# Gated products kept 2112 and 2064 bytes apart in SBUF, in place of 2048, in a two-block float32 transformer kernel

## The chip, the cores and the metric

The kernel runs on one core of a Trainium2 chip. The metric is the device time of one execution in microseconds (us); before the change it is 2239.21 us, the median of three runs (2238.70 to 2240.01).

## What is computed

Two transformer blocks follow each other on a sequence of 256 tokens with 2048 features, all in float32. The first block mixes tokens by differential attention and a sparse attention with three branches, the second by window attention and a gated recurrence. Each ends in a feed-forward part, and only these two parts matter here:

```python
# first block: D_FF = 5632
h = rms_norm(x, pre_ffn_norm[l])
u = causal_dwconv(h @ w_up[l], conv_w[l], conv_b[l])
gate, up = jnp.split(u, 2, axis=-1)
y = (jax.nn.gelu(gate, approximate=True) * up) @ w_down[l]
x = x + rms_norm(y, post_ffn_norm[l])
```

The second block has D_FF_2 = 8192, and its gated product is `max(u, 0) * u`, from one up projection, with no convolution. In the kernel the products that go into `w_down` are called gT1 in the first block and gT2 in the second.

## The kernel before, in words

**Float32 by three matmuls.** Every weight and every activation is held as a high part (rounded to the matmul's float32r) and a low part (what the rounding left). A product is high times high, high times low and low times high, summed in PSUM. So each weight tile of 1024 columns per partition is read by a DMA into one of 8 slots of `stage`, ACT copies it to `whi` (4 slots), and DVE writes `stage - whi` to `wlo` (4 slots). TensorE waits for the semaphore `lo_done`, multiplies, and gives the slots back through `tile_used`.

**The order of the work.** There are four GEMMs per block: the input projection, the output projection, the up projection and the down projection. The last two are split in halves, which run as up a, down a, up b, down b. An up stage (`feat`, lines 2024 and 2028 on TensorE) has the weights stationary and the activations `actu` moving. A down stage (`tok`) has the gated products stationary and the weights `whi` and `wlo` moving. The output projection of the second block (`out2`) runs the same `tok` code with `act2` as its stationary operand. The down stages have 12 tiles by 4 column blocks (down1a), 10 by 4 (down1b), and 16 by 4 twice (down2a, down2b). A tile holds two chunks of 128 features, and each chunk takes three matmuls for each of the two token halves. That is 12 matmuls a tile, so 576 + 480 + 768 + 768 = 2592 in the four down stages.

**One chunk of a down stage** (lines 1908 to 1913 of the kernel before):

```python
def chunk(o, lhs, k, s, c, t, ends):
    h, l = whi[:, s, c * NW:(c + 1) * NW], wlo[:, s, c * NW:(c + 1) * NW]
    ah, al = lhs[:, k, t * P:(t + 1) * P], lhs[:, k, S + t * P:S + (t + 1) * P]
    nc.tensor.matmul(o, ah, h, start=k == 0, stop=False)
    nc.tensor.matmul(o, ah, l, start=False, stop=False)
    return nc.tensor.matmul(o, al, h, start=False, stop=ends and c == TC - 1)
```

`lhs` is gT1 or gT2, `[128, chunks, 512]`: a chunk has 256 high values and then 256 low ones, 2048 bytes in all, and the chunks lie back to back. Each matmul loads 128 values per partition of it as weights, which is 512 bytes in one run, and streams 512 columns of `whi` or `wlo`.

**Who writes the gated products.** Inside the loop of an up stage, ACT writes the high parts of a block of features (line 818, two chunks at a time in the first block and four in the second) and DVE the low parts (line 1268). In both, the chunk's number comes from the loop's register. The products wait in `post` until then. In the first block `pre`, 4 rows of 258 values, holds the up projection ahead of the convolution: DVE fills it (lines 1234 and 1238), and ACT and DVE read it shifted by 0, 1 and 2 values (lines 805 and 1249). In the second block the same two DVE lines write to `lowsum`, 4 rows of 256 values without a gap (`lowsum` and `post` are parts of the tensor `grow`, under whose name the trace shows them). TensorE begins a down stage before the last block of products is there, and waits for it (semaphore `g_lo`) at the last tile of the stage's first column block in block one, and at the last but one in block two.

**Another pair of layouts.** In the first block's attention line 2238 loads the second token half of the values as weights, from `VS` (rows of 256 values) or from `VWG` (rows of 280, allocated right behind `VS`). Each load takes 128 values per partition, as in a down stage.

**Memory.** All tensors are placed by a stack. The feed-forward tensors are the last on it: the place of the activations, `yacc`, and then gT1 followed by `pre`; gT2 takes the place of these two in the second block, and nothing lies behind it. Waits are all written by hand on named semaphores and none of them depends on an address.

Of the kernel before, what the change touches and what calls it, by code (L numbers as in the profile page):

```python
# [9 lines left out]
F32R = mybir.dt.float32r  # L10
# [6 lines left out]
P = 128  # L17
D = 2048
S = 256
# [184 lines left out]
def build(nc, w, out, scratch, roots):  # L204
# [10 lines left out]
    with ctx:  # L215
        def sb(name, shape, dt=F32, on=ctx):
            return on.enter_context(nc.sbuf_tensor(name, shape, dt))

        cols = sb("cols", [P, 96])  # L220
        convT = sb("convT", [P, 4, 2 * F1 // P])
        stat = sb("stat", [P, 2, 16])
# [94 lines left out]
        ffn = ExitStack()  # L317
        sb("act_place", [P, KC * 2 * S + 1728 // 4], F32R, ffn)
        yacc = sb("yacc", [P, TT, D], F32, ffn)
        both = ExitStack()  # L320
        gT1 = sb("gT1", [P, 24, 2 * S], F32R, both)
        pre = sb("pre", [P, 4, S + 2], F32, both)
        both.close()
        gT2 = sb("gT2", [P, 32, 2 * S], F32R, ffn)
        ffn.close()
        lowsum = grow[:, 0:4 * S].rearrange("p (a s) -> p a s", a=4)
        post = grow[:, 4 * S:8 * S].rearrange("p (a s) -> p a s", a=4)
# [2242 lines left out]
```

How the kernel before makes its waits and increments, by code:

```python
        def then(eng, name, ins):  # L333
            ln[name] += 1
            ins.then_inc(ev("self_" + name), 1)
            eng.wait_ge(ev("self_" + name), ln[name])
# [154 lines left out]
        @block.sync  # L492
# [2 lines left out]
            def tile_in(slot, n, src, dst):  # L495
                sp.wait_ge(ev("lo_done"), n + 1)
                sp.dma_start(dst, src).then_inc(ev(f"landed{slot}"), 16)
# [55 lines left out]
                chunks = TC if kind == "tok" else FC  # L553
                src = w["w_in_2"][0][chunks * j * P:chunks * (j + 1) * P, col:col + wd]
                tile_in(n % STAGES, G["in2"].first + n, src.rearrange("(c p) n -> p c n", p=P),
                        stage[:, n % STAGES, 0:chunks * wd].rearrange("p (c n) -> p c n", c=chunks))
            tok("out2")
            feat("up2a")
            tok("down2a")
            feat("up2b")
            tok("down2b")
            for k in range(PIECES):
                sp.wait_ge(ev("resid"), 3 * PIECES + k + 1)
                t, at = (0, slice(1024 * k, 1024 * k + 1024)) if k < 2 else (1, slice(512 * (k - 2), 512 * (k - 1)))
                sp.dma_start(out[0, t * P:(t + 1) * P, at], x[:, t, at]).then_inc(ev("stored"), 16)
            sp.wait_ge(ev("stored"), 16 * PIECES)
# [2 lines left out]
        @block.gpsimd  # L569
# [18 lines left out]
            pool.dma_start(keepc[:, 0, :, :], w["cmp_keep"]).then_inc(ev("keep_in"), 16)  # L588
            pool.dma_start(keepc[:, 1, :, :], w["cmp_drop"]).then_inc(ev("keep_in"), 16)
            pool.wait_ge(ev("constants_set"), 1)
```

## Time and profile before

| | us |
|---|---|
| median of three runs (lowest, highest) | 2239.21 (2238.70, 2240.01) |
| the profiled execution: from its first to its last instruction | 2235.6 |
| median less that span | 3.6 |
| TensorE busy in it | 2215.5 |
| VectorE (DVE) busy in it | 1416.2 |
| ScalarE (ACT) busy in it | 1118.0 |

The profile describes one execution; its time outside the span isn't listed, so the span is the profiled execution's own time and the 3.6 us are what the median of the runs has on top. In the profile PE is TensorE's matmuls and PEld its weight loads, which overlap the matmuls. A matmul's row gives the time from its start to its modelled end, so the matmuls overlap each other and their durations can't be added; how fast they go is read from their number in a stretch of time.

### The profile page before, as it was taken

What the parts mean: (1) busy time and instruction counts of PE and PEld (TensorE: products, weight loads), DVE (VectorE), ACT (ScalarE), POOL (GpSimd) and SP (SyncE); (2) the same over time, 40 slices, a digit from 0 to 9 for tenths busy, and PEclk for the clock granted to TensorE, in tenths of its full rate; (3) what the DMA queues carried; (4) which work ended last, traced back from release to release, by engine and by line L of the source; (5) the groups of instructions that cost most, each with busy time, mean ns of one, the idle gap of its engine ahead of it and who ended that gap; (6) DMA issues with size and microseconds to landing.
All of it is one profiled execution on the core that took longest, in us unless ns stands there. A gap on an engine that the chain in (4) does not pass through costs nothing.

```text
span 2235.6 us, 34152 instructions
## 1 busy us (share of the span) xinstructions
PE 2215.5 (99%) x12721; PEld 1891.4 (85%) x12721; DVE 1416.2 (63%) x1827; ACT 1118.0 (50%) x1567; POOL 65.7 (3%) x95
## 2 busy tenths in 40 slices
PE   8999999999999999999999999999999999999998
PEld 7888888888888888888888888888888888888887
DVE  6466685677776447777566786657666444666545
ACT  5454464555555445555454554545444444444443
POOL 5100000000000000000000000000000000000000
PEclk9999999999999999999999999999999999999999
DMA  9954455566566666666657455566666666666663
GB/s 291 317 180 133 132 167 181 162 190 205 178 201 195 190 194 189 187 188 200 209 147 206 142 162 160 180 195 167 196 191 193 191 196 190 191 192 188 214 192 112
DMA packets 321663, 418.84 MB, mean 187 GB/s; under 512 B 13566, under 2 KB 233048, under 8 KB 320788
## 3 DMA queue, kind: packets, MB, share of 16 engines
q1 hardware_dynamic: 316548, 398.81, 58.3%
q0 software_dynamic: 4720, 16.49, 2.5%
q10 hardware_dynamic: 288, 2.10, 0.3%
q8 instruction: 69, 1.13, 0.2%
q14 instruction: 38, 0.31, 0.0%
HBM read 414.85 MB, written 2.49 MB: 187 GB/s over the span
## 4 chain that ended last, share of the span: by engine, by line
PE 95%; DVE 2%; DMA 1%; issue 1%; ACT 1%; POOL 0%; POOLq 0%; DVEq 0%; SPq 0%; ACTq 0%
PE PS L2024 25%; PE PS L2028 13%; PE PS L1912 10%; PE PS L1911 10%; PE PS L1913 10%; PE PS L2097 5%; PE PS L2368 3%; PE PS L2100 2%; PE PS L2113 2%; PE PS L2115 2%; PE PS L2114 2%; PE PS L2371 2%; PE PS L2381 1%; PE PS L2383 1%; PE PS L2382 1%
## 5 line engine op out<-in xcount | busy, mean ns | idle before, releaser
L2024 PE MATMUL PS<-actu,whi 128*128 128x512 f32 x2432 | 755.6, 392 | 0.0
L2028 PEld LDWEIGHTS PS<-actu,wlo 128*128 128x128 f32 x2432 | 457.1, 188 | 99.9
L1226 DVE TENSOR_TENSOR wlo<-stage,whi 128x1024 fp32r<-128x1024 f32 x296 | 360.4, 1223 | 216.5 <-ACT whi L790 216.2
L1198 DVE TENSOR_TENSOR wlo<-stage,whi 128x1024 fp32r<-128x1024 f32 x245 | 298.9, 1225 | 301.2 <-ACT whi L732 301.2
L2028 PE MATMUL PS<-actu,wlo 128*128 128x256 f32 x2432 | 480.0, 279 | 0.0
L790 ACT ACTIVATE whi<-stage 128x1024 fp32r<-128x1024 f32 x296 | 311.4, 1057 | 304.9 <-PE PS L2028 291.6
L732 ACT ACTIVATE whi<-stage 128x1024 fp32r<-128x1024 f32 x245 | 258.7, 1060 | 344.6 <-PE PS L1913 321.4
L2024 PEld LDWEIGHTS PS<-actu,whi 128*128 128x128 f32 x2432 | 368.4, 188 | 0.6 <-issue 0.4
L1913 PE MATMUL PS<-whi,gT 128*128 128x512 f32 x864 | 336.4, 389 | 0.0
L1912 PE MATMUL PS<-wlo,gT 128*128 128x512 f32 x864 | 336.4, 389 | 0.0
L1911 PE MATMUL PS<-whi,gT 128*128 128x512 f32 x864 | 336.4, 389 | 0.0
L1629 DVE TENSOR_TENSOR wlo<-stage,whi 128x1024 fp32r<-128x1024 f32 (+2 forms) x125 | 145.3, 1166 | 109.0 <-ACT whi L983 108.7
L983 ACT ACTIVATE whi<-stage 128x1024 fp32r<-128x1024 f32 (+2 forms) x125 | 125.8, 1010 | 150.0 <-PE PS L2100 79.8
L1911 PEld LDWEIGHTS PS<-whi,gT 128*128 128x128 f32 x864 | 162.3, 188 | 33.8
L1913 PEld LDWEIGHTS PS<-whi,gT 128*128 128x128 f32 x864 | 162.2, 188 | 33.6
L1912 PEld LDWEIGHTS PS<-wlo,gT 128*128 128x128 f32 x864 | 162.2, 188 | 33.2
L2097 PE MATMUL PS<-act,whi 128*128 128x512 f32 x512 | 164.5, 403 | 0.0
L1837 DVE TENSOR_TENSOR wlo<-stage,whi 128x1024 fp32r<-128x1024 f32 (+1 forms) x86 | 102.9, 1204 | 62.4 <-ACT whi L1134 61.8
L1134 ACT ACTIVATE whi<-stage 128x1024 fp32r<-128x1024 f32 (+1 forms) x86 | 89.3, 1044 | 90.0 <-PE PS L2371 45.6
L2368 PE MATMUL PS<-act,whi 128*128 128x512 f32 x384 | 122.5, 400 | 0.1
L2100 PEld LDWEIGHTS PS<-act,wlo 128*128 128x128 f32 x512 | 96.3, 188 | 22.6
L2100 PE MATMUL PS<-act,wlo 128*128 128x256 f32 x512 | 101.0, 279 | 0.0
(338 smaller groups left out, 2482.4 us busy)
## 6 DMA issues: line engine op xcount, KB each, us to landing
stage<-in_w_up SPq DMA_DIRECT2D x304, 512.0 KB, 3.9
stage<-in_w_down SPq DMA_DIRECT2D x216, 512.0 KB, 4.2
stage<-in_w_in SPq DMA_DIRECT2D x160, 512.0 KB, 3.8
stage<-in_w_out SPq DMA_DIRECT2D x64, 512.0 KB, 4.2
stage<-in_w_in SPq DMA_DIRECT2D x16, 256.0 KB, 4.0
DQK<-in_cmp_k_w POOLq DMA_DIRECT2D x8, 512.0 KB, 6.6
DQK<-in_cmp_v_w POOLq DMA_DIRECT2D x8, 512.0 KB, 6.3
stage<-in_w_in SPq DMA_DIRECT2D x8, 280.0 KB, 8.3
```

Source lines behind the costliest of these rows:

```text
L732: nc.scalar.activation(whi[:, s % SPLITS, 0:wd], stage[:, s % STAGES, 0:wd], ACT.Copy)\
L790: nc.scalar.activation(whi[:, j % SPLITS, :], stage[:, j, :], ACT.Copy).then_inc(ev("hi_done"), 1)
L1198: nc.vector.tensor_tensor(wlo[:, s % SPLITS, 0:wd], stage[:, s % STAGES, 0:wd], whi[:, s % SPLITS, 0:wd].bitcast(F32), ALU.subtract).then_ ...
L1226: nc.vector.tensor_tensor(wlo[:, j % SPLITS, :], stage[:, j, :], whi[:, j % SPLITS, :].bitcast(F32), ALU.subtract).then_inc(ev("lo_done"), 1)
L1911: nc.tensor.matmul(o, ah, h, start=k == 0, stop=False)
L1912: nc.tensor.matmul(o, ah, l, start=False, stop=False)
L1913: return nc.tensor.matmul(o, al, h, start=False, stop=ends and c == TC - 1)
L2024: nc.tensor.matmul(o, whi[:, j % SPLITS, at], actu[:, k, :], start=k == 0, stop=False)
L2028: last = nc.tensor.matmul(o[:, S:2 * S], wlo[:, j % SPLITS, at], actu[:, k, 0:S], start=False, stop=k == KC - 1)
L2097: nc.tensor.matmul(o, whi[:, s, at], act1[:, at_k, :], start=at_k == 0, stop=False)
L2100: last = nc.tensor.matmul(o[:, S:2 * S], wlo[:, s, at], act1[:, at_k, 0:S], start=False, stop=at_k == KC - 1)
L2368: nc.tensor.matmul(o, whi[:, s, at], act2[:, at_k, :], start=at_k == 0, stop=False)
```

## The change

Each of the two tensors is allocated with some unused values behind every chunk, and a view without those is used everywhere. gT1 has 16 values (64 bytes) behind each of its 24 chunks and gT2 has 4 values (16 bytes) behind each of its 32. So chunk k starts at 2112k or 2064k bytes from the tensor's start, in place of 2048k. gT1 becomes 1536 bytes longer, which moves `pre` up by as much; gT2 becomes 512 bytes longer. No instruction is named, added or removed.

```diff
+        def spaced(name, chunks, gap, on):
+
+            return sb(name, [P, chunks, 2 * S + gap // 4], F32R, on)[:, :, 0:2 * S]
...
-        gT1 = sb("gT1", [P, 24, 2 * S], F32R, both)
+        gT1 = spaced("gT1", 24, 64, both)
         pre = sb("pre", [P, 4, S + 2], F32, both)
         both.close()
-        gT2 = sb("gT2", [P, 32, 2 * S], F32R, ffn)
+        gT2 = spaced("gT2", 32, 16, ffn)
```

## Rows read from the trace of the kernel before

**Rows 1.** The page: span and busy time of each engine.

```profile
span 2235.6 us, 34152 instructions
...
PE 2215.5 (99%) x12721; PEld 1891.4 (85%) x12721; DVE 1416.2 (63%) x1827; ACT 1118.0 (50%) x1567; POOL 65.7 (3%) x95
```

**Rows 2.** The page: the chain that ended last, by engine and by line.

```profile
PE 95%; DVE 2%; DMA 1%; issue 1%; ACT 1%; POOL 0%; POOLq 0%; DVEq 0%; SPq 0%; ACTq 0%
PE PS L2024 25%; PE PS L2028 13%; PE PS L1912 10%; PE PS L1911 10%; PE PS L1913 10%; PE PS L2097 5%; PE PS L2368 3%; PE PS L2100 2%; PE PS L2113 2%; PE PS L2115 2%; PE PS L2114 2%; PE PS L2371 2%; PE PS L2381 1%; PE PS L2383 1%; PE PS L2382 1%
```

**Rows 3.** Stretches of up1a, down1a, down1b, out2, down2a, down2b: busy time, (x) starts, clock.

```profile
460.00:660.00 200.00, 200.00 (x1161) 176.24 (x1160) 149.03 (x183) 111.91 (x137) 0.00 (x0) 1.00 0.62 191
690.00:815.00 125.00, 125.00 (x553) 103.55 (x552) 62.87 (x59) 54.91 (x59) 0.00 (x0) 1.00 0.62 194
1042.00:1140.00 98.00, 98.00 (x434) 81.20 (x433) 57.76 (x62) 44.48 (x54) 0.54 (x1) 1.00 0.59 187
1442.00:1500.00 58.00, 58.00 (x258) 48.02 (x257) 30.34 (x30) 26.55 (x34) 0.00 (x0) 1.00 0.66 207
1705.00:1870.00 165.00, 165.00 (x730) 136.71 (x729) 78.27 (x65) 68.53 (x68) 0.00 (x0) 1.00 0.63 192
2056.00:2210.00 154.00, 154.00 (x681) 127.57 (x680) 80.20 (x73) 64.72 (x70) 0.54 (x1) 1.00 0.59 188
```

**Rows 4.** The chain in down1b, in order of time: start, us, what.

```profile
1039.65 0.23 PE PS L1911
...
1068.00 0.23 PE PS L1913
```

**Rows 5.** Line 1911, its matmuls and weight loads: duration ns min/median/max.

```profile
L1911 PEld LDWEIGHTS PS<-whi,gT x864: 187/188/189, 688.0 to 2226.3; 128*128 128x128 f32 x173
L1911 PE MATMUL PS<-whi,gT x864: 388/389/395, 688.1 to 2226.6; 128*128 128x512 f32 x173
L1911 PEld LDWEIGHTS PS<-whi,act x144: 187/188/191, 406.2 to 1519.0; 128*128 128x128 f32 x144
```

**Rows 6.** TensorE's line 2115 by form: 512 and 256 columns, busy, mean ns.

```profile
L2115 PE MATMUL PS<-whi,act 128*128 128x512 f32 x176 | 68.6, 390 | 0.0
...
L2115 PE MATMUL PS<-whi,act 128*128 128x256 f32 x32 | 9.1, 283 | 0.0
```

**Rows 7.** Tile gT: who writes it, and its loop registers' instructions.

```profile
L818 ACT ACTIVATE gT<-grow x38: 632/635/1062, 458.5 to 2067.7; 128x512 f32 x18, 128x1024 f32 x12, 128x512 fp32r<-128x512 f32 x4, 128x1024 fp32r<-128x1024 f32 x4
L1268 DVE TENSOR_TENSOR gT<-grow,gT x38: 680/685/1227, 459.6 to 2068.8; 128x512 f32 x18, 128x1024 f32 x12, 128x512 fp32r<-128x512 f32 x4, 128x1024 fp32r<-128x1024 f32 x4
...
L1268 DVEq FUSED_REGOPS  x36: 53/99/110, 480.8 to 2041.6; - x36
```

**Rows 8.** The page, splits in the up stages: busy, mean ns, idle before them.

```profile
L1226 DVE TENSOR_TENSOR wlo<-stage,whi 128x1024 fp32r<-128x1024 f32 x296 | 360.4, 1223 | 216.5 <-ACT whi L790 216.2
...
L790 ACT ACTIVATE whi<-stage 128x1024 fp32r<-128x1024 f32 x296 | 311.4, 1057 | 304.9 <-PE PS L2028 291.6
```

**Rows 9.** DVE in down1b, in order of time: the last products of up1b.

```profile
1055.16 0.69 DVE L1268 TENSOR_TENSOR gT<-grow,gT 128x512 fp32r<-128x512 f32 x1 [0.70 <-ACT gT L818]
```

**Rows 10.** Line 1234: one DVE operation into `pre` and into `lowsum`.

```profile
L1234 DVE TENSOR_TENSOR pre<-PS,grow x22: 1215/1217/1218, 447.6 to 1041.9; 128x1024 f32<-128x1024 f32 x22
L1234 DVE TENSOR_TENSOR grow<-PS,grow x16: 1215/1217/1218, 1550.3 to 2055.6; 128x1024 f32<-128x1024 f32 x16
```

**Rows 11.** Line 2238: weight loads of the second rows of VS and VWG.

```profile
L2238 PEld LDWEIGHTS PS<-work,VS x16: 188/188/189, 118.0 to 227.3; 128*128 128x128 f32 x16
...
L2238 PEld LDWEIGHTS PS<-work,VWG x16: 188/188/190, 125.2 to 234.8; 128*128 128x128 f32 x16
```

## The prediction, made before the changed kernel was run

> **What bounds the kernel now.** I read the page first. TensorE is busy for 2215.5 of 2235.6 us and no other engine for more than 63% of the span [rows 1]. The chain that ended last says the same in another way: 95% of it lies on PE, and the three lines of a down stage, 1911 to 1913, hold 10% each [rows 2]. So the change can matter in one way above all: by how fast TensorE goes through the down stages, where gT1 and gT2 are its weights. Durations of single matmuls don't tell that, since they overlap. The stretches do: 552 weight loads begin in 125 us of down1a, 433 in 98 us of down1b, 729 in 165 us of down2a and 680 in 154 us of down2b [rows 3], which is 226.3 to 226.5 ns for one matmul in each. In down1b the chain steps from the first matmul at 1039.65 to one at 1068.00, 125 matmuls later [rows 4]: 226.8 ns. The granted clock is 1.00 in all these stretches, which is 2.4 GHz [rows 3]. PE is busy in every one of their microseconds, so no wait stands on this path that the change could take away. The four stages have 2592 matmuls, some 587 us at 226.6 ns, 26% of the span.
>
> **The change part by part.** The sum is made against the profiled execution's span of 2235.6 us; the median of the runs, 2239.2, is 3.6 us more, and I add what changes to that.
>
> *Weight loads from the moved chunks.* A load takes 187 to 189 ns for all 864 loads of line 1911 from gT [rows 5], and a new one begins every 226.6 ns, so 38 ns are to spare in each matmul. A load still reads one run of 512 bytes; only where the run begins is new. No row shows a run that begins at a step of 2064 or 2112 bytes. The nearest rows are the loads of line 2238. The second rows of VS and VWG begin 2144 bytes apart, which is not a multiple of 64 (it is 33.5 times 64), and both take 188 ns [rows 11]. I take 188 ns again. Bounds: below, nothing is gained, since a shorter load would only wait longer; above, a load of up to 226 ns is covered, and what is beyond that goes on the path 2592 times (the second rival).
>
> *The pace of the matmuls.* Here a gain can't be excluded by the loads alone. By the durations of one line at two widths, 390 and 283 ns for 512 and 256 columns [rows 6], a column takes 107 / 256 = 0.418 ns and 512 columns 214 ns. So 12.6 of the 226.6 ns belong to something that each matmul pays once. If that were a collision of the weights' reads with the moving ones, other addresses could lower it. The bounds are 214 ns (2592 x 12.6 = 33 us less) and, for a collision that appears, as much again on the other side. I take 226.6 unchanged, from the nearest row: out2 runs the same code with act2 as its weights, in another place, and 257 loads begin in 58 us, 225.7 ns each, within the one load in 257 that such a count can miss [rows 3]. In up1a the roles are exchanged (the tile of weights is stationary, the activations move), and the extra is there too: 1160 loads in 200 us are 172.4 ns for the mean of a 512 and a 256 column matmul, 160.5 ns of columns at 0.418 and 11.9 ns beside them [rows 3]. An extra of about 12 ns that stays while the tensors, their places and their roles change looks like a cost of every matmul and not of these addresses.
>
> *Writing gT.* ACT and DVE write it 38 times each, 635 and 685 ns at the median, 1062 and 1227 at most [rows 7]. A gap between rows costs DVE nothing where it can be compared: line 1234 takes 1217 ns into `pre`, whose rows have 8 unused bytes between the parts written, and 1217 into `lowsum`, which has none [rows 10]. So I add nothing. What hides an error in this: a tile's split is 1057 ns on ACT and 1223 on DVE, together 2.3 us, and the engines begin it when TensorE gives back the oldest of four slots, three tiles ahead of its use. ACT still stands idle for 305 us ahead of these splits, almost all of it waiting for PE [rows 8]. Down-stage tiles take 12 x 0.2266 = 2.72 us, so three are 8.2 us, and a write that took twice as long, 1.2 us more, would still leave over 4 us. At the end of an up stage the tightest place is down1b: the last low parts end at 1055.85 [rows 9], and TensorE needs them at its tenth tile, 9 x 2.72 = 24.5 us after 1039.65 [rows 4], at 1064.1. That cover is 8.3 us.
>
> *Address arithmetic.* In the loops the chunk's address is a register product, by 528 or 516 values in place of 512. These are 36 instructions on DVE's sequencer of 99 ns at the median [rows 7], in number as before. Even if each became two, 3.6 us would spread over 36 loop turns under the same cover of over 4 us each. TensorE's chunk numbers are constants.
>
> *What moves and what queues.* `pre` moves by 1536 bytes with its rows unchanged; gT2 is the last tensor. No DMA reads or writes these tensors, so SP's and POOL's queues issue what they did, and every wait is on the same count. Nothing is queued behind a new wait, because there is none.
>
> The sum: 0 + 0 + 0, so 2235.6 for the span and 2239.2 us for the median. A count of 433 to 729 loads fixes the pace to about 0.2%, 0.5 ns; over 2592 matmuls that is 1.3 us, and the three runs spread by 0.7 us to either side. So if this case holds I expect 2237 to 2241.5. About 0.2%, 4.5 us, is what a measurement of this kernel can tell from no change.
>
> **The rivals.** *Faster: the extra was a collision.* TensorE reads weights and moving columns at once. If the 12.6 ns come from both tensors lying at the same phase of 2048 bytes, the gaps break that for every chunk but the first. All of it gone is 2239.2 - 33 = 2206 us; half of it, 2223. For it speaks that the extra exists and that nothing in the trace explains it. Against it speak out2 and up1a, as above [rows 3], and the 188 ns of every load, which show no sign of a disturbed read [rows 5]. The Trainium skill, TensorE: Matmul & The Clock Gate, "Back-to-back issue gap", gives N / 2.4 + 2.5 ns for a warm matmul, 215.8 ns at 512 columns. By that figure 10.8 of the extra don't belong to the matmul itself, and this rival would give an estimated 2211 us; no stretch here shows that pace. Another page speaks against: the Trainium skill, SBUF — State Buffer, "Who interferes with whom", gives TensorE two independent read ports, for moving columns and for weights, and by that rule this rival has no collision to remove; the even 187 to 189 ns of the loads agree with it [rows 5]. By the rows alone I give this rival 0.10.
>
> *Slower: the load outgrows its cover.* In gT2 a chunk begins at 16k bytes past a multiple of 2048, so three of four chunks no longer begin at a multiple of 64 relative to the first. If such a run cost the load extra fetches, the matmul behind it would wait, from a load of 226.6 ns on. A load longer by a quarter, 235 ns, would delay each by 8.4 ns: 1536 x 3/4 x 8.4 = 9.7 us, so 2249 us; by a half, 282 ns, 64 us, so 2303. Against it speak the loads from VWG [rows 11] and the 38 ns to spare [rows 5]; for it only that no row has this step. I give it 0.08.
>
> *The change does nothing at all to the addresses that count.* If the base of the tensors already differs from that of `whi` in phase, the gaps only trade one harmless phase for another. Time 2239.2, as forecast; nothing in the time can tell it apart. Chance 0.02.
>
> **How the numbers follow.** The forecast has 0.80, faster 0.10, slower 0.08, no effective change 0.02. So the same within 0.2% has 0.82. The range is 2239.2 plus and minus the 4.5 us at which the other cases begin, 2234.7 to 2243.7; it leaves out no more than those two.
>
> **What would show it.** In the changed profile the four down stretches should hold the same number of loads per microsecond (226 to 227 ns each), line 1911's loads should stay at 188 ns, lines 818 and 1268 at 635 and 685 ns, and the chain should keep its 10% for each of lines 1911 to 1913. The prediction is wrong if the pace in down1a and down1b, or in down2a and down2b, moves by more than 2 ns: 1056 x 2 or 1536 x 2 ns is 2 to 3 us. If only the second pair slows, it is the load from 16-byte steps; if both speed up, it was a collision.

## The result: 0.5% slower, and where the time went

The changed kernel takes 2250.71 us, the median of three runs (2250.06 to 2251.12), and the kernel before 2239.21. The ratio is 1.0052 (95% interval 1.0032 to 1.0071): 11.5 us slower. The forecast was no change, and the range ended at 2243.7.

The page of the changed kernel, the lines that answer to [rows 1] and [rows 2]:

```profile
span 2249.3 us, 34152 instructions
...
PE 2227.7 (99%) x12721; PEld 1890.9 (84%) x12721; DVE 1416.8 (63%) x1827; ACT 1118.0 (50%) x1567; POOL 65.7 (3%) x95
...
PE 97%; DVE 1%; issue 1%; ACT 0%; DMA 0%; POOL 0%; POOLq 0%; DVEq 0%; SPq 0%; ACTq 0%
```

Everything but TensorE is as it was. Its matmuls are busy for 12.2 us more, with the same number of them, while its loads are busy for 0.5 us less. Lines are numbered 4 higher now.

Stretches of the changed kernel as in [rows 3]: up1a, and four of the same lengths inside the down stages (moved by 2 to 10 us, as the stages start later). The columns are the stretch, its length, and the busy time and starts of PE, PEld, DVE, ACT and POOL, then the granted clock, the DMA share and GB/s:

```profile
460.00:660.00 200.00, 200.00 (x1162) 175.99 (x1161) 149.22 (x183) 112.66 (x139) 0.00 (x0) 1.00 0.61 190
692.00:817.00 125.00, 125.00 (x541) 101.44 (x541) 61.80 (x58) 53.58 (x57) 0.00 (x0) 1.00 0.62 191
1046.00:1144.00 98.00, 98.00 (x425) 79.54 (x424) 57.09 (x60) 43.58 (x54) 0.54 (x1) 1.00 0.59 186
1712.00:1877.00 165.00, 165.00 (x715) 134.04 (x714) 76.52 (x64) 67.49 (x67) 0.00 (x0) 1.00 0.62 189
2066.00:2220.00 154.00, 154.00 (x667) 125.11 (x667) 78.64 (x71) 63.71 (x69) 0.54 (x1) 1.00 0.60 189
```

The up stage holds 1161 loads in 200 us, against 1160. The down stages hold 541, 424, 714 and 667 loads where there were 552, 433, 729 and 680. So a matmul takes 230.9 to 231.1 ns there, against 226.3 to 226.5, at the same granted clock of 1.00 and with TensorE never idle. By the starts in the trace, first matmul to last, the stages went from 130.4, 108.6, 173.9 and 173.9 us to 133.2, 111.0, 177.4 and 177.4. Unrounded that is 12.3 us, all of the 11.5 us between the medians. The two spans differ by 13.7: another 1.7 us passed before the first gT matmul (it starts at 689.8 in place of 688.1 [rows 5]), where nothing is changed, and that start lies between 688 and 690 us in runs below that leave this part alone; the rest of the kernel took 0.3 us less.

Line 1915 of the changed kernel (1911 before), loads and matmuls, ns as min/median/max, beside [rows 5]:

```profile
L1915 PEld LDWEIGHTS PS<-whi,gT x864: 187/188/192, 689.6 to 2240.1; 128*128 128x128 f32 x173
L1915 PE MATMUL PS<-whi,gT x864: 387/394/402, 689.8 to 2240.3; 128*128 128x512 f32 x173
```

The loads still take 188 ns. What has become longer is the matmul, 394 ns at the median in place of 389, and with it the distance to the next.

The decisive view is the chain in down2a, one chunk after the other. Six matmuls belong to a chunk, and every second matmul of line 1915 begins one. The rows are the starts of chunks 14, 15, 16, 17, 18 and 19 in the stage's second column block (start us, us, what):

```profile
1773.04 0.24 PE PS L1915
...
1774.44 0.23 PE PS L1915
...
1775.80 0.23 PE PS L1915
...
1777.16 0.23 PE PS L1915
...
1778.53 0.23 PE PS L1915
...
1779.92 0.24 PE PS L1915
```

Chunk 14 takes 1.40 us, 15 and 16 take 1.36 each, 17 takes 1.37 and 18 takes 1.39; at 226.7 ns a chunk would take 1.36. All blocks of gT2 repeat this, with period 16: chunks 15, 16, 31 and 0 run at the old pace, chunks 1 and 17 at 228.0 and chunks 2 to 14 at 229.4 to 233.8 ns a matmul. In gT1 the means repeat with period 4: 230.0, 233.0, 233.3 and 230.3. Sixteen steps of 16 bytes and four of 64 are both 256 bytes. That suggests a cost that goes by where a chunk lies modulo 256.

A step of 2048 bytes keeps this place and steps of 2112 and 2064 don't. In the kernel before every such place was the same: by their addresses on the stack, act2, gT1 and gT2 all begin a multiple of 2048 bytes from `whi` and `wlo`.

### The profile page after: what moved, and what is told of

It is laid out like the page before. It is cut to its first block, busy times and chain, and to the rows that moved or that the text cites. A ratio compares the mean times of both kernels' runs of the same rounds, so it can differ in the third digit from the quotient of the medians.

```text
span 2249.3 us, 34152 instructions
## 1 busy us (share of the span) xinstructions
PE 2227.7 (99%) x12721; PEld 1890.9 (84%) x12721; DVE 1416.8 (63%) x1827; ACT 1118.0 (50%) x1567; POOL 65.7 (3%) x95
## 4 chain that ended last, share of the span: by engine, by line
PE 97%; DVE 1%; issue 1%; ACT 0%; DMA 0%; POOL 0%; POOLq 0%; DVEq 0%; SPq 0%; ACTq 0%
PE PS L2028 25%; PE PS L2032 13%; PE PS L1917 10%; PE PS L1915 10%; PE PS L1916 10%; PE PS L2101 5%; PE PS L2372 4%; PE PS L2104 2%; PE PS L2117 2%; PE PS L2119 2%; PE PS L2118 2%; PE PS L2375 2%; PE PS L2385 2%; PE PS L2386 1%; PE PS L2387 1%
## 5 line engine op out<-in xcount | busy, mean ns | idle before, releaser
L1915 PE MATMUL PS<-whi,gT 128*128 128x512 f32 x864 | 340.4, 394 | 0.0
L1917 PE MATMUL PS<-whi,gT 128*128 128x512 f32 x864 | 340.3, 394 | 0.0
```

## The experiments

**Is it the step, the chunk's own alignment, or its place?** First, other gaps.

```diff
-        gT1 = sb("gT1", [P, 24, 2 * S], F32R, both)
+        gT1 = spaced("gT1", 24, 256, both)
-        gT2 = sb("gT2", [P, 32, 2 * S], F32R, ffn)
+        gT2 = spaced("gT2", 32, 32, ffn)
```

> Gaps of 256 bytes in the first block and 32 in the second. Theory P (place): a matmul of a down stage pays by where its weights start relative to the moving columns, modulo 256 bytes, since in the changed kernel the pace repeats every 16 chunks of 16 bytes and every 4 chunks of 64. Then down1a and down1b go back to 226.7 ns a matmul (130.4 and 108.6 us) and down2a and down2b stay near 231.9 ns (178 us each). Rival C (change): what costs is that the next chunk's weights aren't a multiple of 2048 bytes on from the last; then down1a and down1b stay at 231 or more. Rival A (alignment): the weights' own start modulo 256 decides; here it expects what P does.

Measured: 2248.28 us, against 2239.29 for the kernel before in the same series. Stretches in down1a and down2a of this run:

```profile
692.00:817.00 125.00, 125.00 (x553) 103.56 (x552) 62.52 (x58) 54.59 (x58) 0.00 (x0) 1.00 0.64 194
1710.00:1875.00 165.00, 165.00 (x711) 133.25 (x710) 74.71 (x62) 66.75 (x67) 0.00 (x0) 1.00 0.62 188
```

With 2304 bytes between chunks down1a is back at 552 loads, 226.7 ns, so a step other than 2048 costs nothing by itself: rival C falls. The place modulo 256 is back as well, though 2304 is no multiple of 2048. With 32 bytes the second block has 232.6 ns, a little above the 231.9 expected.

Next, everything 64 bytes on.

```diff
+        sb("pad_all", [P, 64 // 4])
         stage = sb("stage", [P, STAGES, TILE])
```

> No gaps, but 64 unused bytes in front of all the large tensors, so that weights, moving columns and everything else start 64 bytes on together. P (place relative to the moving columns): all relations are as before, so 226.7 ns in the four down stages and a time within 3 us of the kernel before. A (own alignment): no load starts at a multiple of 256 any more, so the down stages go to 230 to 233 ns and the kernel is 9 to 16 us slower, more if the other stages pay too. C (change): as before.

Measured: 2239.12 us, against 2239.29. All four down stages are at 226.7 ns. No load starts at its old place modulo 256, and none pays: rival A falls.

Then gT alone, without gaps.

```diff
+        sb("pad1", [P, 64 // 4], F32, both)
         gT1 = sb("gT1", [P, 24, 2 * S], F32R, both)
...
+        sb("pad2", [P, 128 // 4], F32, ffn)
         gT2 = sb("gT2", [P, 32, 2 * S], F32R, ffn)
```

> No gaps; gT1 as a whole starts 64 bytes later and gT2 as a whole 128 bytes later. P: every chunk pays, 230 to 235 ns a matmul in the first block (by chunks 64 bytes off in the changed kernel, 233) and 232 to 236 in the second (by chunks 128 bytes off, 234): down1a 134 us, down2a 179 to 180 us. C: chunks lie 2048 bytes apart again, so 226.7 ns in all four. A: as P.

Measured: 2256.40 us, against 2239.29. Its down1a and down2a:

```profile
692.00:817.00 125.00, 125.00 (x538) 100.70 (x537) 60.68 (x56) 52.64 (x57) 0.00 (x0) 1.00 0.61 189
1714.00:1879.00 165.00, 165.00 (x709) 132.72 (x708) 76.42 (x63) 66.42 (x66) 0.00 (x0) 1.00 0.61 188
```

Both blocks run at 233.3 ns, in every chunk, although the step is 2048 again. That is 6.6 ns more per matmul, 17.2 us over 2592 of them, and the time rose by 17.1. ACT and DVE, which write `whi` and `wlo` meanwhile, need not be at work for it: the trace of this run has 24 stretches of two matmuls in which neither has an instruction running, and they take 233.3 ns a matmul too.

**Who is the partner?** `whi` and `wlo` are moved, and with them all that lies behind them on the stack; gT1 is put back by hand to its old place modulo 256.

```diff
+        sb("pad_w", [P, 64 // 4])
         whi = sb("whi", [P, SPLITS, TILE], F32R)
...
+        sb("pad1", [P, 192 // 4], F32, both)
         gT1 = sb("gT1", [P, 24, 2 * S], F32R, both)
```

> 64 unused bytes ahead of whi and wlo alone (stage stays), and 192 more ahead of gT1, so that gT1 is 256 bytes on from its old place and gT2 64 bytes. P with whi and wlo as the partner: gT1 against them is off by 192, so the first block's down stages go to 230 to 234 ns a matmul although gT1 keeps its own place modulo 256; gT2 has moved with them and stays at 226.7. Rival S: the partner is another tensor that stayed (stage, into which the DMAs write): then the first block stays at 226.7 and the second goes to 233. Up stages 172.6 by both, since their activations moved along with whi.

Measured: 2241.88 us, against 2237.83. Its down1a and down2a:

```profile
692.00:817.00 125.00, 125.00 (x548) 102.57 (x547) 61.73 (x58) 54.63 (x58) 0.00 (x0) 1.00 0.62 192
1710.00:1875.00 165.00, 165.00 (x729) 136.69 (x728) 78.31 (x65) 68.30 (x68) 0.00 (x0) 1.00 0.62 193
```

The 728 loads of the second line are the old pace, 226.7 ns: gT2 has moved together with `whi` and `wlo`, and `stage` has not. gT1, at its own old place modulo 256, pays 2.2 ns (228.9). So the partner is not `stage`, and rival S falls; of the tensors that moved, `whi` and `wlo` are those that these matmuls read. The size is a miss: 230 to 234 was expected, and a place of 192 costs a third of that of 64 or 128.

**Is it the load of the next weights against the columns that move meanwhile, one to one?** `wlo` is moved and `whi` is not (what lies behind `wlo` moves along).

```diff
+        sb("pad_l", [P, 64 // 4])
         wlo = sb("wlo", [P, SPLITS, TILE], F32R)
...
+        sb("pad1", [P, 192 // 4], F32, both)
         gT1 = sb("gT1", [P, 24, 2 * S], F32R, both)
```

> 64 unused bytes ahead of wlo alone, and 192 more ahead of gT1: against whi gT1 is at 0 and against wlo at 192, gT2 is at 64 against whi and at 0 against wlo. In each three matmuls two move whi and one moves wlo. Theory P1, the load of the next weights is read against the columns that move at that time: in the first block only the matmul that moves wlo pays, a mean of 226.7 + 6.6 / 3 = 229 ns; in the second the two that move whi pay, 231 ns. Rival P2, any difference in place between the streams that follow each other costs as much as a full one: 232 to 234 in both.

Measured: 2283.61 us, against 2237.83 (the up stages pay as well, 176.3 ns in up1b). The down stages have 232.0 ns in the first block and 234.4 in the second, so P1 (229 and 231) is wrong and P2 is near. In the second block gT2 has moved with `wlo` and all behind it, and only `whi` (and `stage`, ruled out above) has stayed, so `whi` is a partner. Two of three matmuls would have paid there and one not; in fact the mean is above the 233.3 of a stage where all have a bad place. A model in which each matmul pays for its own place and no other isn't enough.

**The curve.** Five runs moved the activations of the up stages separately in the two blocks, and four of them gT1 and gT2 as wholes too, for example (only some of the lines):

```diff
+        sb("pad_u1", [P, 224 // 4], F32, ups)
+        actu1 = sb("actu1", [P, KC, 2 * S], F32R, ups)
...
+        sb("pad1", [P, 16 // 4], F32, both)
         gT1 = sb("gT1", [P, 24, 2 * S], F32R, both)
```

> No gaps; the activations that move through the up stages start 192 bytes later in the first block (then 0 from the tiles of weights modulo 256, before 64) and 64 bytes later in the second (then 128). The weights' loads start where they did. P: the up stages' pace changes: at 0 it falls from 172.6 ns a matmul to 171 or below (up1a 262.2 us to 260 or less), at 128 it rises to 174 to 178 (up2a 173.9 us to 176 or more); down stages 226.7. A and C: both up stages stay at 172.6 ns, since no load's start and no step has changed.

> Up stages: the activations start 32 bytes past the weights' place modulo 256 in the first block and 192 in the second (64 before). Down stages: gT1 starts 16 bytes past, gT2 240. P for the down stages: 226.7 in all four, as the chunks at 16 and 240 bytes of the changed kernel have it. For the up stages P only says that the pace depends on the place: 0 and 128 gave 174.2 and 64 gives 172.6, so 172 to 176; if the up stages wanted the smallest distance, 32 would be near 174.2, if they want one of 64, between.

> Up stages: activations at 16 bytes past the weights in the first block and at 96 in the second. Down stages: gT1 at 32, gT2 at 224. P for the down stages: both pay, 230 to 233 ns, as the chunks at 32 and 224 bytes of the changed kernel (231.8 and 232.3). Up stages 172 to 176, one point each of the curve; below 172 would be a gain over the kernel before.

> Down stages: gT1 as a whole 192 bytes past the moving columns modulo 256 (now by moving gT1; it was whi and wlo that were moved when 192 gave 228.9), gT2 208. Theory P3: only the distance counts, and a stage runs at one of a few steady paces: 228.9 again at 192, and 226.7 to 233.3 at 208. Rival: gT1's own place counts too; then 192 gives something else than 228.9. Up stages: activations 48 bytes past the weights in the first block and 224 in the second; no theory gives the pace, 172 to 178 by the seven points so far; below 172.4 would be a gain over the kernel before.

> Down stages: gT1 8 bytes past the moving columns, gT2 248. If the reads go by pieces of 16 bytes, a run of 512 bytes that starts between two of them touches one piece more: 226.7 to 233.3 at both. By P3 (distance alone, 0 and 240 good, 16 bad) 248 lies between two good ones and gives 226.7, and 8 lies between a good and a bad one, either. Up stages: 80 bytes in the first block, 160 in the second, 172 to 178; below 172.4 would be a gain.

Measured, with the runs above (up stages: up1b or up2b, the mean of matmuls with 512 and 256 columns):

| distance of gT past whi that the edit asked for, bytes | 0 | 8, 16, 32 | 64 | 128 | 192 | 208, 224 | 240, 248 |
|---|---|---|---|---|---|---|---|
| place as built | 0 | 32 | 64 | 128 | 192 | 224 | 0 |
| ns a matmul, down stages | 226.7 | 233.3 | 233.3 | 233.3 | 228.9 | 233.3 | 226.7 |

| distance of the activations past whi that the edit asked for | 0 | 16, 32 | 48, and 64 (before) | 80, 96 | 128 | 160 | 192 | 224 |
|---|---|---|---|---|---|---|---|---|
| place as built | 0 | 32 | 64 | 96 | 128 | 160 | 192 | 224 |
| ns a matmul, up stages | 174.2 | 173.4 | 172.6 | 176.7 | 174.2 | 175.9 | 173.4 | 175.7 |

Where several runs end at one place, their paces agree within 0.03 ns. The times were 2245.90 us (up stages at 0 and 128), 2251.67, 2267.04, 2257.65 and 2263.27, against 2237.8 to 2239.3 for the kernel before. In the fourth of these five, 192 came from moving gT1 and gave the same 228.9 as when `whi` was moved: it is the distance that counts. Two expectations missed. For 16 bytes the chunks of the changed kernel had promised 226.7, and the run gave 233.3: gT1 did not lie at 16 but at 32, as in the next run. And for the up stages the equal place, 0, is not the best one, but 64 is, where the kernel before has them. No run has a whole tensor at 8, 16, 208, 240 or 248. Here are the rows for 16 and 240 bytes (down1a and down2a of the second run of the five), and down1a of the third, where gT1 was meant to lie at 32:

```profile
695.00:820.00 125.00, 125.00 (x537) 100.64 (x537) 60.82 (x57) 53.31 (x57) 0.00 (x0) 1.00 0.61 188
1720.00:1885.00 165.00, 165.00 (x730) 136.63 (x729) 77.60 (x64) 67.86 (x68) 0.00 (x0) 1.00 0.65 194
...
695.00:820.00 125.00, 125.00 (x537) 100.67 (x536) 59.35 (x56) 53.52 (x57) 0.00 (x0) 1.00 0.60 187
```

What went before counts as well; that is seen in the changed kernel, where chunks of different places follow each other. In gT2 chunk 16 (place 0) has 226.7 ns behind chunk 15 (place 240), and chunk 17 (place 16) goes on with it for five of its six matmuls (1.37 us in the chain above). In gT1 every fourth chunk lies at place 0 too, but behind one at 192, and there the mean is 230.0: the first four of its six steps take 228 to 236 ns, the last two 226. The chain of the changed kernel in down1a, the starts of chunks 4 (place 0) and 5 in the second column block, 1.38 us apart:

```profile
728.83 0.23 PE PS L1915
...
730.21 0.24 PE PS L1915
```

So a matmul's own place doesn't set its pace alone. How a stage would go that lies at 16 or 240 throughout isn't shown.

**Other layouts without the cost.** Gaps of 256 bytes in the first block, and 240 bytes of padding ahead of gT2, which put it 256 bytes on, at place 0 again.

```diff
-        gT1 = sb("gT1", [P, 24, 2 * S], F32R, both)
+        gT1 = spaced("gT1", 24, 256, both)
...
+        sb("pad2", [P, 240 // 4], F32, ffn)
         gT2 = sb("gT2", [P, 32, 2 * S], F32R, ffn)
```

> gT1's chunks 256 bytes apart, gT2 without gaps but 240 bytes on from its old place: two other layouts that keep every chunk where the pace was 226.7 ns. Theory P3: 226.7 in all four down stages and the time of the kernel before within 0.1%. Rival C, that room between chunks or another place costs something by itself beyond the down stages' pace: 5 to 12 us more, as in the changed kernel.

Measured: 2238.87 us (median of 11 runs, 2237.82 to 2242.01) against 2238.66 (15 runs, 2237.03 to 2241.19), ratio 1.0002 (95% interval 0.9993 to 1.0011). Its down1a and down2a:

```profile
692.00:817.00 125.00, 125.00 (x554) 103.52 (x553) 62.67 (x58) 54.70 (x58) 0.00 (x0) 1.00 0.64 194
1710.00:1875.00 165.00, 165.00 (x729) 136.62 (x729) 76.96 (x63) 67.67 (x68) 0.00 (x0) 1.00 0.63 194
```

Room between chunks, or ahead of them all, is free as long as the place modulo 256 stays. No run was faster than the kernel before beyond the spread of the runs: of the places tried in either table, its own are among the best.

## Why the prediction was wrong, step by step

**What bounds the kernel** was right: the time moved by the pace of TensorE in the down stages, and by nothing else beyond the spread of the runs. The prediction's own test, a pace that moves by more than 2 ns, is the view that shows it.

**The pace of the matmuls** is the step that failed. It was put at 0, "from the nearest row": out2 with act2. That row could not bear the weight, since act2 stands at the same place modulo 256 as gT1 and gT2 did. The prediction argued that the extra of 12 ns stays "while the tensors, their places and their roles change". The places had changed, but by multiples of 2048 from the moving columns, which the stack's sizes in the code would have shown. (The prediction's last rival asks whether the bases differ from `whi` in phase; they do not, so every shift was away from the good state.) The other row, up1a, has its activations at 64 and its extra is as large, but there the weights and the moving columns have changed roles, and the second table shows another curve for it. The term measured is 4.4 to 4.8 ns by the rows of the stretches; by the starts it is 12.3 us over 2592 matmuls.

**The bounds** were named and then not used. The prediction wrote "for a collision that appears, as much again on the other side", 33 us, and the range ended at +4.5 us. The static shifts, 17 us, would have been inside that bound. Nothing but the two unfit rows spoke for the narrow range.

**Weight loads**: they stay at 188 ns, as forecast. But the 38 ns of cover speak for the load alone, and the even 188 ns were read as a sign that no read is disturbed. The matmul got longer although its load did not, so the slower rival, in which the load outgrows its cover, is wrong in its mechanism. Its 2249 us lies next to the measured 2250.7 by chance: it put the cost on three of four chunks of gT2 alone, and gT1 pays as much per matmul.

**The faster rival** had the right place to look and the wrong sign. For the down stages both tensors at the same phase is a good state, not the collision; and the phase comes round after 256 bytes, not 2048. The figure of the Trainium skill, TensorE: Matmul & The Clock Gate, "Back-to-back issue gap" (215.8 ns at 512 columns by its formula, which it gives for a single matmul by itself), was reached in no down stage of any run; the least was 226.7. The rule of the Trainium skill, SBUF — State Buffer, "Who interferes with whom", that TensorE's two read ports are independent, doesn't cover what was measured: the same loads and the same columns take 226.7 or 233.3 ns by the distance between them alone. The measurement decides.

**Writing gT, addresses, waits** were rightly put at nothing. Lines 818 and 1268 (now 822 and 1272) have 635 and 687 ns at the median, against 635 and 685 [rows 7]:

```profile
L822 ACT ACTIVATE gT<-grow x38: 631/635/1064, 460.4 to 2078.1; 128x512 f32 x18, 128x1024 f32 x12, 128x512 fp32r<-128x512 f32 x4, 128x1024 fp32r<-128x1024 f32 x4
L1272 DVE TENSOR_TENSOR gT<-grow,gT x38: 682/687/1229, 461.4 to 2079.2; 128x512 f32 x18, 128x1024 f32 x12, 128x512 fp32r<-128x512 f32 x4, 128x1024 fp32r<-128x1024 f32 x4
```

**What stays open.** Shown is that the distance between weights and moving columns modulo 256 changes the pace, and that the pace depends on the matmuls before too. Which reads meet in the hardware, if any do, and why 192 costs a third, no run here tells; the model of one load against one stream (P1) failed. Whole tensors were measured at multiples of 32 bytes only.

## What to carry to other kernels

In a kernel whose TensorE is never idle, where its operands lie is part of the pace: before moving, padding or shrinking anything on a stack of tensors, work out the distance of stationary and moving operands modulo 256 bytes and keep it. Take it from the addresses in the built program and not from the padding as written: 8 and 16 bytes moved a tensor here by 32, and 240 by 256. A row of another tensor is evidence for a new place only if that tensor lies at a different one. When a term has bounds and no row between them, the bounds belong in the range.

## What was not expected of the hardware

- The same matmul (512 columns, float32r) starts every 226.7 or every 233.3 ns at the same granted clock of 1.00, by a shift of its weights of 32 bytes (places 0 and 32). Of the six places at which a whole tensor lay, only 192 gave a pace between the two.
- The matmuls before count: a chunk at place 0 runs at 226.7 ns a matmul where all lie there, and at 230.0 behind a chunk at place 192.
- The weight loads' rows don't show any of this: 188 ns at the median at either pace. It is the matmul's row (389 or 394 ns) and the number of starts in a stretch that do.
